# Modulation vectors by column-tiled matmuls, three shared weight slots, down weights one chunk behind

**Profile.** One profiled execution on the slowest core, in us unless ns is written; L12 is line 12 of the kernel. 1 busy time (PEld: TensorE's weight loads), 2 busy tenths in 40 slices (PEclk: granted clock), 3 DMA queues, 4 the chain that ended last, 5 costly groups with the idle time before them and its releaser, 6 DMA issues.

```text
span 245.6 us, 2744 instructions; the slowest of 8 cores (237.7 to 245.6 us)
## 1 busy us (share of the span) xinstructions
PE 186.7 (76%) x802; PEld 141.8 (58%) x802; DVE 158.6 (65%) x208; ACT 95.1 (39%) x122; POOL 90.9 (37%) x55
## 2 busy tenths in 40 slices
PE   0474205996959889557559999999999999995692
PEld 0043205995959354124557887877877877773270
DVE  1168386832628798286579277577568569569964
ACT  2610000101000770211549669658657667570010
POOL 0100000000080634720460845965874764659100
PEclk9999999999788999967556999999999999999659
DMA  5999999999999999999995759899999999999002
GB/s 128 319 337 241 334 311 323 301 336 312 362 315 327 307 289 332 297 347 332 342 354 231 286 188 391 272 323 352 328 320 344 348 339 339 341 318 305 31 4 85
DMA packets 17707, 71.76 MB, mean 292 GB/s; under 512 B 1594, under 2 KB 2778, under 8 KB 13339
## 3 DMA queue, kind: packets, MB, share of 16 engines
q1 hardware_dynamic: 16352, 70.83, 87.1%
q10 hardware_dynamic: 1340, 0.76, 1.2%
HBM read 70.66 MB, written 0.92 MB: 291 GB/s over the span
## 4 chain that ended last, share of the span: by engine, by line
PE 34%; DMA 33%; DVE 15%; issue 8%; ACT 5%; POOL 2%; SPq 2%; DVEq 0%; ACTq 0%; POOLq 0%
DMA ring<-w_ada 16%; DMA win<-w_in 9%; PE ps L912 8%; DMA wo<-w_out 8%; PE ps L914 7%; PE ps L913 7%; DVE gu_lo L698 6%; ACT gu_hi L422 4%; DVE acc L557 3%; PE ps L897 3%; PE ps L810 3%; PE ps L757 2%; POOL rsqk L475 1%; DVE h2f L684 1%; PE ps L936 1%
## 5 line engine op out<-in xcount | busy, mean ns | idle before, releaser
L557 DVE SCALAR_TENSOR_TENSOR acc<-ring,cact,acc 128x512 f32<-128x512 f32 x84 | 66.8, 845 | 21.6 <-DMA ring<-w_ada 20.4
L528 POOL TENSOR_TENSOR d_lo<-d_raw,d_hi 128x1024 fp32r<-128x1024 f32 x22 | 63.3, 2899 | 38.2 <-ACT d_hi L434 38.2
L698 DVE TENSOR_TENSOR gu_lo<-gu_raw,gu_hi 128x2048 fp32r<-128x2048 f32 x21 | 53.9, 2602 | 14.0 <-ACT gu_hi L422 14.0
L422 ACT ACTIVATE gu_hi<-gu_raw 128x2048 fp32r<-128x2048 f32 x22 | 41.3, 1909 | 4.0 <-DMA gu_raw<-w_gu 4.0
L912 PE MATMUL ps<-gu_hi,h_hi 128*128 128x512 f32 x88 | 37.2, 423 | 4.5 <-DVE h_lo L691 2.6
L914 PE MATMUL ps<-gu_hi,h_lo 128*128 128x512 f32 x88 | 35.5, 403 | 0.0
L913 PE MATMUL ps<-gu_lo,h_hi 128*128 128x512 f32 x88 | 35.4, 403 | 0.0
L749 PE MATMUL ps<-ones,acc 128*128 128x1 f32 x64 | 12.5, 323 | 15.7 <-DVE acc L557 15.7
L912 PEld LDWEIGHTS ps<-gu_hi,h_hi 128*128 128x128 f32 x88 | 17.2, 195 | 10.7 <-issue 7.6
L749 PEld LDWEIGHTS ps<-ones,acc 128*128 128x128 f32 x64 | 12.5, 296 | 16.6 <-issue 16.6
L434 ACT ACTIVATE d_hi<-d_raw 128x2048 fp32r<-128x2048 f32 x11 | 20.9, 1904 | 0.0
(11 more groups left out here) (148 smaller groups left out, 242.9 us busy)
## 6 DMA issues: line engine op xcount, KB each, us to landing
gu_raw<-w_gu SPq DMA_DIRECT2D x22, 1024.0 KB, 13.0
ring<-w_ada SPq DMA_DIRECT2D x18, 1024.0 KB, 16.0
d_raw<-w_d SPq DMA_DIRECT2D x11, 1024.0 KB, 9.4
ring<-w_ada SPq DMA_DIRECT2D x12, 512.0 KB, 17.8
win<-w_in SPq DMA_DIRECT2D x10, 512.0 KB, 18.5
wo<-w_out SPq DMA_DIRECT2D x1, 2048.0 KB, 21.9
wo<-w_out SPq DMA_DIRECT2D x2, 1024.0 KB, 19.2
x_sb<-x SPq DMA_DIRECT2D x1, 512.0 KB, 5.9
```

Source lines behind the costliest of these rows:

```text
L422: a.activation(gu_hi[s][:, ks, :], gu_raw[s][:, ks, :], ACT.Copy).then_inc(guhi_done, 1)
L528: g_.tensor_tensor(d_lo[s][:, f, :], d_raw[s][:, f, :], d_hi[s][:, f, :].bitcast(F32), ALU.subtract).then_inc(dlo_done, 1)
L557: ins = v_.scalar_tensor_tensor(out=a, in0=w, scalar=cact[:, 2, k:k + 1], in1=a, op0=ALU.mult, op1=ALU.add)
L698: v_.tensor_tensor(gu_lo[s][:, ks, :], gu_raw[s][:, ks, :], gu_hi[s][:, ks, :].bitcast(F32), ALU.subtract).then_inc(gulo_done, 1)
```

**Starting point.**

| what | before |
|---|---|
| time, median of 3 | 247.77 us |
| lowest, highest of the three | 247.6, 252.08 us |
| span of the profiled execution (slowest core) | 245.6 us |
| spans of the 8 cores | 237.7 to 245.6 us |
| granted TensorE clock, median of die 0 and die 1 | 0.921, 0.932 |
| PE, DVE, ACT, POOL busy | 186.7, 158.6, 95.1, 90.9 us |
| DMA | 71.76 MB, mean 292 GB/s |
| chain that ended last | PE 34%, DMA 33%, DVE 15%, issue 8% |

**Reference program.**

```python
c_act = jax.nn.silu(c)                                   # one row of 1024
mod = c_act @ w_ada + b_ada                              # 1024 x 6144, 24 MB
shift1, scale1, gate1, shift2, scale2, gate2 = split(mod, 6)
h = rmsnorm(x, norm1_gain) * (1.0 + scale1) + shift1
q, k, v, p = split(h @ w_in)                             # 1024 x 1280
attn_out = sliding_window_attention(q, k, v, q_gain, k_gain, attn_sinks, rel_bias_table)
pool_out = multiscale_pool(p, w_pool, pool_scale)
merged = concatenate([rmsnorm(attn_out, attn_out_gain), rmsnorm(pool_out, pool_out_gain)])
x = x + gate1 * (merged @ w_out)                         # 1024 x 1024
h2 = rmsnorm(x, norm2_gain) * (1.0 + scale2) + shift2
ffn = (jax.nn.silu(h2 @ w_gate) * (h2 @ w_up)) @ w_down  # 1024 x 2816 twice, 2816 x 1024
x = x + gate2 * ffn
```

**Modification.**

- The modulation vectors are made on TensorE. silu(c) stands in column 0 of a zeroed 32-column stationary tile (cvec), and each 512-column half of each 128-row block of w_ada is streamed through one of four 32-column groups of the array (tile_position (0, 0), (0, 32), (0, 64), (0, 96)), in f32. ScalarE copies the bank to SBUF; two-column or broadcast matmuls sum its rows into columns or rows. All folds on VectorE go.
- w_ada and w_in are laid out on the host so that each partition of a piece reads 8 KB in one run (4 KB, 2 KB in halves, before).
- The second and the fifth w_ada block get places of their own in slots C and B (RING_OF), and the sixth is loaded between FFN chunk 0's and chunk 1's gate and up weights, used behind gate_up(1) and made into rows in chunks 3 and 4.
- w_in comes in five loads of 1 MB, w_out in four; v is projected behind q and the sums of squares, two p blocks later than before.
- The relative-bias scratch is written to HBM ahead of the normalisation of x, and the bias is masked on VectorE later.
- In the FFN, load, split and product of the down weights of chunk j stand one chunk later; the last chunk is not split: its products are f32 matmuls on the raw weights, with the last down weights in two loads. The gating reads the down banks directly.

```diff
-            def load_ada(v, first=0, end=PIECES):
-                mm = ADA[v]
-                for i in range(first, end):
-                    rows = w_ada[2 * i * P:2 * (i + 1) * P, mm * D:(mm + 1) * D].rearrange("(k p) n -> p k n", p=P)
...
+        RING_OF = ((ring, ring_in, 16), (ring_c, ring_c_in, 16), (ring, ring_in, 32), (ring, ring_in, 48),
+                   (ring_b, ring_b_in, 16), (ring, ring_in, 64))
+        FREED_BY = {2: 0, 3: 2, 5: 3}
+        LAST = NCH - 1
+        GATE_AT = (3, 4)
+            def load_ada(v):
+                buf, landed, _ = RING_OF[v]
+                for i in range(PIECES):
+                    if v in FREED_BY:
+                        sp.wait_ge(ada_ps, FREED_BY[v] * PIECES + i + 1)
+                    sp.dma_start(buf[:, i], w_ada[v, i]).then_inc(landed[i], 16)
...
             load_ada(0)
             load_ada(1)
-            for j in range(NB):
-                sp.dma_start(win[:, j], w_in[j]).then_inc(win_in[j], 16)
-                if j % 2 and j // 2 < PIECES:
-                    load_ada(2, j // 2, j // 2 + 1)
+            for j in range(NB // 2):
+                sp.dma_start(win[:, 2 * j:2 * j + 2], w_in[j]).then_inc(win_in[j], 16)
             sp.dma_start(wpl[:, :, :], w_pool).then_inc(pool_in, 16)
+            load_ada(2)
+            sp.wait_ge(ada_ps, 2 * PIECES)
+            for i in (2, 3, 0, 1):
+                sp.dma_start(wo[:, 2 * i:2 * i + 2, :], w_out[:, 2 * i:2 * i + 2, :]).then_inc(wo_in[i], 16)
             load_ada(3)
-            sp.dma_start(wo[:, KT // 2:, :], w_out[:, KT // 2:, :]).then_inc(wo_pool_in, 16)
-            for n in range(NH):
-                load_ada(4, n, n + 1)
-                sp.dma_start(wo[:, 0:KT // 2, half(n)], w_out[:, 0:KT // 2, half(n)]).then_inc(wo_attn_in[n], 16)
-            load_ada(4, NH)
+            sp.wait_ge(p_ps, 2)
+            load_ada(4)
...
+            load_gu(0)
             load_ada(5)
+            load_gu(1)
+            load_d(0)
+            for j in range(2, NCH):
+                load_gu(j)
+                load_d(j - 1)
+            load_d(LAST)
...
+            def keep_mod(v):
+                a.wait_ge(ada_ps, (v + 1) * PIECES)
...
+                a.activation(mod_sb[:, v % 2, :], bank(B_ADA[v]), ACT.Copy).then_inc(mod_kept, 1)
...
-            def fold(v, k, h):
...
-                    ins = v_.tensor_scalar(a, w, cact[:, 2, 0:1], None, ALU.mult)
-                else:
...
-                    ins = v_.scalar_tensor_tensor(out=a, in0=w, scalar=cact[:, 2, k:k + 1], in1=a, op0=ALU.mult, op1=ALU.add)
...
+            def ada_piece(v, i):
+                buf, in_, landed = RING_OF[v]
+                pe.wait_ge(in_[i], landed)
+                for n in range(NH):
+                    for k in range(2):
+                        q = 32 * (2 * n + k)
+                        last = pe.matmul(bank(B_ADA[v])[q:q + 32, :], cvec[:, 2 * i + k, :], buf[:, i, k, half(n)], start=i == 0,
+                                         stop=i == PIECES - 1, tile_position=(0, q))
+                last.then_inc(ada_ps, 1)
...
+            def sum_rows(v, g, n):
+                pe.matmul(bank(B_ROWS[g][n]), ones[32 * g:32 * g + 1, :], grow[32 * g:32 * g + 1, half(n)], start=True, stop=False)
+                pe.matmul(bank(B_ROWS[g][n]), wide2[:, n, :], mod_sb[:, v % 2, :], start=False, stop=True).then_inc(half_ps, 1)
...
+            pe.wait_ge(o_evac, 2)
+            for i in range(2):
+                ada_piece(3, i)
             pe.wait_ge(atg_done, 1)
...
+            for i in range(2, PIECES):
+                ada_piece(3, i)
+            for i in range(PIECES):
+                ada_piece(4, i)
...
+                if j == LAST:
...
+                        last = pe.matmul(bank(B_GU[j % 3]), h2f[:, k, :], gu_raw[s][:, k, :], start=k == 0, stop=k == KT - 1)
...
             for j in range(NCH):
-                if j + 1 < NCH:
+                if j < LAST:
                     gate_up(j + 1, 0)
                 turn(j)
-                if j + 1 < NCH:
+                if j < LAST:
                     gate_up(j + 1, 1)
-                else:
-                    bias_rows(1)
-                down(j)
-            sum_rows(5, 1)
+                if j == 0:
+                    for i in range(PIECES):
+                        ada_piece(5, i)
+                if j in GATE_AT:
+                    n = GATE_AT.index(j)
+                    pe.wait_ge(mod_kept, 6)
...
+                    sum_rows(5, 1, n)
+                if j >= 1:
+                    down(j - 1)
+            last_down()
...
-    win = A(wi.reshape(kt, P, -1, P).transpose(2, 1, 0, 3))
+    win = A(wi.reshape(kt, P, -1, 2, P).transpose(2, 1, 3, 0, 4))
+    ada = np.asarray(w_ada)[0].reshape(kt // 2, 2, P, 6, D).transpose(3, 0, 2, 1, 4)
```

More of the change, by code:

```diff
@@ L86, in build_program @@
     NH = D // HALF
-    NB = w_in.shape[0]
+    NB = 2 * w_in.shape[0]
     QB = 2
@@ L93, in build_program @@
     E = HALO + P
-    assert D == KT * P and w_in.shape[2] == KT and NB == PB + NP and NH == 2
+    assert D == KT * P and w_in.shape[3] == KT and NB == PB + NP and NH == 2
     rel_dram = nc.dram_tensor("rel_scratch", (NQ, CHUNK, 3 * CHUNK), F32, kind="Internal").ap()
@@ L198, in build_program @@
             sem(n) for n in ("cols_in", "ident_in", "x_before_in", "inv_in", "table_in", "x_in", "grow_in", "pool_in"))
[L199 to L203, removed]
+        ring_in, ring_b_in, ring_c_in = ([sem(f"{r}_in{i}") for i in range(PIECES)] for r in ("ring", "ring_b", "ring_c"))
+        win_in = [sem(f"win_in{j}") for j in range(NB // 2)]
+        wo_in = [sem(f"wo_in{i}") for i in range(KT // 2)]
         gu_in = [[sem(f"gu_in{s}{h}") for h in range(2)] for s in range(SLOTS)]
         d_in = [sem(f"d_in{s}") for s in range(SLOTS)]
+        last_d_in = [sem(f"last_d_in{f}") for f in range(2)]
         out_sem = sem("out_sem")
-        consts_done, cexp_done = sem("consts_done"), sem("cexp_done")
+        consts_done, cexp_done, cvec_done = sem("consts_done"), sem("cexp_done"), sem("cvec_done")
         ssx_done, rsx_done, xn_done, xT_ps, inv_ps, inv_done = (
@@ L211, in build_program @@
             sem(n) for n in ("rel_ps", "rel_done", "rel_out", "bias_in", "bias_done"))
-        fold_done = [sem(f"fold_done{h}") for h in range(NH)]
+        ada_ps, mod_kept = sem("ada_ps"), sem("mod_kept")
         mod_ps, mod_done, half_ps, half_done = (
@@ L294, in _, with load_d @@
                     sp.dma_start(gu_raw[s][:, ks, :], w_gu[j][:, ks, :]).then_inc(gu_in[s][h], 16)
+            def load_d(j):
+                s = j % SLOTS
                 if j >= SLOTS:
                     sp.wait_ge(down_ps, j - SLOTS + 1)
-                sp.dma_start(d_raw[s][:, :, :], w_d[j]).then_inc(d_in[s], 16)
-            load_ada(5)
+                if j < LAST:
+                    sp.dma_start(d_raw[s][:, :, :], w_d[j]).then_inc(d_in[s], 16)
+                    return
+                for f in range(2):
+                    sp.dma_start(d_raw[s][:, f, :], w_d[j][:, f, :]).then_inc(last_d_in[f], 16)
+            load_gu(0)
+            load_ada(5)
+            load_gu(1)
[4 more added lines that the diff above has]
+            load_d(LAST)
             for n in range(NH):
@@ L309, in _ @@
             a.dma_start(inv_row[:, :, :], inv_count).then_inc(inv_in, 16)
-            a.dma_start(grow[:, :, :], gate_b).then_inc(grow_in, 16)
+            for g in range(2):
+                a.dma_start(grow[32 * g:32 * g + 1, :], gate_b[:, g, :]).then_inc(grow_in, 16)
             a.wait_ge(cols_in, 16)
@@ L319, in _ @@
             a.activation(sq2[0:CHUNK, :], before[:, :], ACT.Square, accum_out=ssx[0:CHUNK, 1:2]).then_inc(ssx_done, 1)
+            def keep_mod(v):
+                a.wait_ge(ada_ps, (v + 1) * PIECES)
+                if v >= 2 and ADA[v - 2] in GATES:
+                    a.wait_ge(half_ps, NH * (GATES.index(ADA[v - 2]) + 1))
+                elif v >= 2:
+                    a.wait_ge(mod_ps, COLUMNS.index(ADA[v - 2]) + 1)
+                a.activation(mod_sb[:, v % 2, :], bank(B_ADA[v]), ACT.Copy).then_inc(mod_kept, 1)
             a.wait_ge(rel_ps, 1)
             a.activation(rel_sb[:, :], bank(B_Q)[0:NQ, 0:3 * CHUNK], ACT.Copy).then_inc(rel_done, 1)
+            a.wait_ge(rel_done, 1)
+            a.dma_start(rel_dram, rel_sb[:, :].unsqueeze(1).broadcast_to([NQ, CHUNK, 3 * CHUNK])).then_inc(rel_out, 16)
             a.wait_ge(inv_ps, 1)
@@ L379, in evac_pt, with gate_rows @@
                 a.activation(pt[:, g].rearrange("p c n -> p (c n)"), bank(B_PT[g]), ACT.Copy).then_inc(pt_evac, 1)
+            def gate_rows(g, n):
+                a.wait_ge(half_ps, NH * g + n + 1)
+                a.activation(gbc[:, half(n)], bank(B_ROWS[g][n]), ACT.Copy).then_inc(half_done, 1)
+            for n in range(NH):
+                gate_rows(0, n)
             evac_pt(0)
-            for n in range(NH):
-                a.wait_ge(half_ps, n + 1)
```

(219 more changed lines are left out.)

92 lines of the change are left out of this document (50 added, 42 removed).

**After the run.** The kernel now needs 24.7% more time.

| what | before | after |
|---|---|---|
| time, median | 247.81 us | 309.14 us |
| ratio, 95% interval | | 1.247 (1.245 to 1.250) |
| span of the profiled execution | 245.6 us | 307.9 us |
| PE, DVE, ACT, POOL busy | 186.7, 158.6, 95.1, 90.9 us | 219.9, 93.3, 92.4, 85.9 us |
| DMA, mean rate | 71.76 MB, 292 GB/s | 71.76 MB, 233 GB/s |

The kernel is 61.3 us slower, by 25%. Now and then an execution falls into a slower state with a lower granted clock; the medians here are over all executions, the ratios over the others alone.

The account below looks back on a forecast made before the run. The prediction took the weight stream to bound the kernel where the change acts, apart from a dip and the tail. 247.8 - 14 (tail) - 4 (dip) - 2 (longer runs) + 1.5 (vector five) gave 229 us, range 221 to 240.

Parts of the forecast that it names:

- The FFN steps keep about 9 us each: FFN: steps stay about 9 us, PE and weight stream both full; vector five's 3 us of PE costs 1 to 2 us.
- half clock only with serial column tiles: Strongest way to slower: column tiles one after another and PE at half granted clock, pushing the FFN back, about 255 us.
- The column tiles run side by side: Modulation matmuls on PE: four column tiles of a piece overlap, 24 pieces cost about 19 us; chance about two in three.
- The serial way: Modulation matmuls on PE: column tiles run one after another, 76 us of PE instead of about 19; total 236 to 245 us.
- 29 us more with a third hidden: Serial tiles: vectors four to six put 12 x 2.4 = 29 us more on PE, about a third hidden.
- the 255 us with half clock: Slower case: serial tiles with PE at half granted clock, each of twelve pieces taking 6.3 us, the FFN pushed back.
- The sixth vector leaves the tail, 14 us off: Behind 220 us: the sixth modulation vector no longer ends the chain; some 12 us remain against 26, 14 us off.
- The 12 us that the forecast left there: Tail behind the last weights: four f32 down matmuls (3.2 us), gating (2.8), output store, part of last gate and up matmuls.
- 1 to 2 were counted: FFN: vector five adds 3 us of PE, cancelling part of the gain; 1 to 2 us back.
- The dip at 120 to 160 us returns 4 us, longer runs 2 us: Weight stream: three slots let loads run ahead, 4 of 5.6 us back; longer runs lift 310 GB/s at 20 to 60 us.

**Why the prediction was wrong.**

Forecast were 229 us and faster; measured were 309.14 us against 247.81 before, 61.3 us slower. The main cause is one position in ScalarE's queue: the high part of chunk j - 1's down weights is made behind the transposed activations of chunk j. With that split moved ahead of the silu and nothing else, the changed kernel took 253.22 us; the old kernel with its own split put behind the activations took 307.92 us. In the profile, the time from chunk 0's `act_hi` to chunk 9's grew from 80.2 to 141.5 us, by 61.3 us, the whole loss. TensorE's waits for the low parts of the down weights came to 46.0 us in the changed kernel; before it had none.

Point by point:

- **"The FFN steps keep about 9 us each."** This is the step that failed. It was taken from the busy shares of before (TensorE 19.45 of 20 us) and from the amount of work, which the change hardly alters. The order of the work wasn't followed through ScalarE, GpSimd and TensorE. Followed in the trace, it gives 0.4 (copy) + 1.9 (split) + 6.7 (low part) + 5.8 (down and gate products up to the transposes) plus short hand-overs: 15.3 us in the plain steps, and 20.5 in the two that also make the gate2 rows. From the diff and the durations of before alone (split 1.9, low part 2 x 2.9, 18 products at 0.23 and the transposes 4.6, hand-overs 0.7) the same walk gives about 13 us, an estimate: enough to forecast a loss instead of a gain. What is over it is 0.9 us of GpSimd standing beside VectorE and some 1.4 us of half clock. A product put one chunk later looks like more slack. It is slack only if the preparation keeps its old place; here the preparation moved later than the product did.
- **The clock.** The granted clock fell to 0.68 to 0.87 in the FFN windows from 160 us on, of the 2.4 GHz that 1.00 stands for. In one plain step of the changed kernel the six down products behind the wait for `d_lo` took 2.9 us at 1.2 GHz, 0.43 each after the first, and the gate products behind them 0.23, at 2.4; that is some 1.4 us of the 15.3. With the split moved ahead of the silu the clock was 1.00 from 140 to 187 and from 200 to 250 us, so the price of the clock is part of the price of the waits. The forecast had named half clock only with serial column tiles; it came by another way.
- **"The column tiles run side by side" (two in three).** Right. A whole vector, 16 matmuls in 32 instructions, took 3.57 us at full clock in the FFN (from its start to that of the next product), 0.89 us for each piece of four tiles. The serial way would be four times 0.79 a piece. The prices given for it were added up wrongly: 29 us more with a third hidden is 19 us, so about 248 us and not 236 to 245, and the 255 us with half clock doesn't follow from twelve pieces of 6.3 us, which alone are 76 us of TensorE. The Trainium skill, page "TensorEngine Tiling (Array Packing)", section "Tiling Modes", says that different tiles can load weights and multiply in parallel; the trace agrees.
- **"The sixth vector leaves the tail, 14 us off."** The mechanism was right, the size smaller, and two thirds of it were paid elsewhere. With the split moved and the copy of the gate2 rows made one step later (244.94 us), the end lies 17.0 us behind chunk 9's `act_hi`, against 26.6 us before: 9.6 us off. The 12 us that the forecast left there hold no down products of chunks 8 and 9, which stand in that tail with 5.5 us. The steps up to chunk 9 last 86.7 against 80.2 us, since TensorE is full and now holds the sixth vector (3.6 us) and its rows (2.1 us twice): 6.5 us back, where 1 to 2 were counted. Net 3.1 us.
- **"The dip at 120 to 160 us returns 4 us, longer runs 2 us."** The rate did rise, to 337 to 339 GB/s at 20 to 40 and 120 to 140 us, and nothing of it reached the end. The 4 MB of the sixth block now stand ahead of the second chunk's weights, for which TensorE waits 8.0 us; the first `act_hi` comes at 139.0 us with the two moves in ScalarE's queue and at 138.8 us before. With the two moves and without that load (one run) it came at 129.3 us, so all ahead of it had gained some 9.5 us and the load took them back. That kernel took 238.90 instead of 244.94 us, so 6.0 us of the load's roughly 12 us of stream time lie on the path.
- **A second, smaller wait** was not foreseen: the copy of the gate2 rows stood ahead of `act_hi` in two steps. With the split moved, moving this copy too gave about 8 us (253.22 to 244.94).

So the sum of the change is +61.3 us as measured and -3.1 us, or 1.2%, with two moves in one queue. Not tried was moving the copy of the gate2 rows without moving the split; in the changed kernel its two steps last 20.5 us where the plain ones last 15.3 to 15.5, which puts it near 10 us, an estimate from the trace alone. Halving GpSimd's columns in the changed kernel gave 37.7 us (one run, 271.47 us): its pair of low parts fell from 6.7 to 2.5 us a step. Not shown is what each other part of the change is worth by itself.

**What to carry to other kernels.**

When a product moves to another step, write down for every engine's queue the order of one step and walk the ring once: the preparation (split, copy, low part) must stay ahead of the instructions in its queue that wait for TensorE in that step. Busy shares of the old order don't tell the length of the new step. An instruction that waits for a late product, like the gate row copy, belongs behind everything in its queue that feeds the next step; and bytes moved out of the tail are only won if the work behind their new place isn't full already.

**What the runs showed of the hardware.**

GpSimd's subtraction and VectorE's lengthen each other. In the changed kernel one subtraction for the low part of the down weights (`d_lo`, GpSimd, 128 x 1024) took 2.35 us alone and up to 4.41 us beside VectorE's `gu_lo`, and one for the gate and up weights (`gu_lo`, VectorE, 128 x 2048) took 2.3 us alone and 4.1 us beside `d_lo`. VectorE's timeline of the changed kernel in the plain step from 222.3 to 237.6 us:

```profile
226.36 2.75 DVE L688 TENSOR_TENSOR gu_lo<-gu_raw,gu_hi 128x2048 fp32r<-128x2048 f32 x1 [3.17 <-ACT gu_hi L458]
...
229.36 4.10 DVE L688 TENSOR_TENSOR gu_lo<-gu_raw,gu_hi 128x2048 fp32r<-128x2048 f32 x1
```

and GpSimd's:

```profile
226.92 4.39 POOL L566 TENSOR_TENSOR d_lo<-d_raw,d_hi 128x1024 fp32r<-128x1024 f32 x1
```

Read together they fit taking turns: `d_lo` to 226.9, `gu_lo` to 229.1, the second `d_lo` to 231.3, the second `gu_lo`, begun at 229.36, to 233.46, some 2.2 us behind that. The Trainium skill, page "SBUF — State Buffer", section "SBUF: two separate sides", says that a VectorE operation with two SBUF inputs and a GpSimd operation hold their shared port one at a time for the whole instruction; the trace agrees. Two us of the 6.7 us of `d_lo` in each ring were such a turn: where VectorE had no split to do, the pair took 4.68 us.
